# HGRN gates by seven block products, and HGRN scores as packed 64x64 products

## What was changed

**Gates.** Two feature tiles, the two halves of the 1024-long sum and the two halves of the tokens make a product of 2x2 blocks; it is done with Strassen's recursion in the form with seven products (`block_product`, four k-tiles each). Some products take sums as operands: T1 to T4 of the activations, made once on VectorE, and S1 to S4 of the weights, made for each pair of tiles. Products are added in PSUM where that is possible; the rest is summed on VectorE (`mix`), and ScalarE applies Silu afterwards, partly on SBUF.

**Scores.** The 64 level of a tile joins its first 64 tokens with its second 64: one 64x64 product into partitions 0 to 63. In the other five products only the two diagonal 64x64 blocks are wanted; they are made as two products, into partitions 0 to 63 and 64 to 127 of the same 64 columns. So a whole head of 1024 tokens takes 512 columns for each of the six, and there is one round in place of two. VectorE picks five times into `SCH`, a packed tile in the spare end of ring slot 1; ScalarE then places the 64 level and the two halves of `SCH` into `SC` (semaphore `placed`). The state products go into U0. The wait of the forget projection moves from the picks to the last state, and the wait for the value projection with the freeing of the chunk moves behind the transposes. As slot 1 holds `SCH`, only the first chunk of the output projection is loaded ahead.

```diff
+def block_product(nc, out, lhs, rhs, add=False):
+
+    kt = lhs.shape[1]
+    for k in range(kt):
+        last = nc.tensor.matmul(out, lhsT=lhs[:, k, :], rhs=rhs[:, k, :], start=k == 0 and not add,
+                                stop=k == kt - 1, skip_group_check=add)
+    return last
...
 def hgrn_gates(nc, M, W, n0, w_gate, prefetch=()):
...
+            def p1(q):
+                if q % 2 == 0:
+                    W.wait(pe, n0 + q // 2)
+                if q >= 2:
+                    pe.wait_ge(first, q - 1)
+                block_product(nc, banks(q)[0], blocks(q)[0], B11).then_inc(lead, 1)
+
+            p1(0)
+            for q in range(PAIRS):
...
+                if q + 1 < PAIRS:
+                    p1(q + 1)
+                if q >= 2 and q % 2 == 0:
+                    pe.wait_ge(end_d, q)
+                    pe.sem_inc(W.used, 1)
+                pe.wait_ge(w_sums, 4 * q + 2)
+                pe.wait_ge(h_sums, 2)
+                block_product(nc, b, S2, T2).then_inc(mid2, 1)
+                pe.wait_ge(w_sums, 4 * q + 3)
+                pe.wait_ge(h_sums, 3)
+                if q >= 2:
+                    pe.wait_ge(mixed, 5 * (q - 2) + 4)
+                block_product(nc, c, S3, T3).then_inc(mid3, 1)
+                if q >= 2:
+                    pe.wait_ge(mixed, 5 * (q - 2) + 5)
+                block_product(nc, d, S1, T1).then_inc(mid1, 1)
+                pe.wait_ge(kept, q + 1)
+                block_product(nc, a, a12, B21, True).then_inc(end_a, 1)
+                pe.wait_ge(h_sums, 4)
+                pe.wait_ge(mixed, 5 * q + 2)
+                block_product(nc, c, a22, T4, True).then_inc(end_c, 1)
+                pe.wait_ge(w_sums, 4 * q + 4)
+                pe.wait_ge(mixed, 5 * q + 3)
+                block_product(nc, d, S4, B22, True).then_inc(end_d, 1)
...
+                act.wait_ge(end_a, q + 1)
+                nc.scalar.activation(out(q, 0, 0), banks(q)[0], ACT.Silu).then_inc(first, 1)
+                act.wait_ge(mixed, 5 * q + 5)
+                nc.scalar.activation(out(q, 0, 1), out(q, 0, 1), ACT.Silu)
+                nc.scalar.activation(M.zt[:, 2 * q + 1, :], M.zt[:, 2 * q + 1, :], ACT.Silu)
...
+            def weight_sums(q):
+                a11, a12, a21, a22 = blocks(q)
+                S1, S2, S3, S4 = WS[q % 2]
+                if q % 2 == 0:
+                    W.wait(dve, n0 + q // 2)
+                if q >= 2:
+                    dve.wait_ge(end_d, q - 1)
+                tt(S1, a21, a22, ALU.add).then_inc(w_sums, 1)
+                dve.wait_ge(w_sums, 4 * q + 1)
+                tt(S2, S1, a11, ALU.subtract).then_inc(w_sums, 1)
+                tt(S3, a11, a21, ALU.subtract).then_inc(w_sums, 1)
+                dve.wait_ge(w_sums, 4 * q + 2)
+                tt(S4, a12, S2, ALU.subtract).then_inc(w_sums, 1)
+
+            def mix(q):
+                a, b, c, d = banks(q)
+                u2, u3, p1 = MIX[q % 2]
+                dve.wait_ge(kept, q + 1)
+                dve.wait_ge(mid2, q + 1)
+                tt(u2, p1, b, ALU.add).then_inc(mixed, 1)
+                dve.wait_ge(mid3, q + 1)
+                dve.wait_ge(mixed, 5 * q + 1)
+                tt(u3, u2, c, ALU.add).then_inc(mixed, 1)
...
+                dve.wait_ge(end_d, q + 1)
+                tt(out(q, 0, 1), u2, d, ALU.add).then_inc(mixed, 1)
+
+            row_sums()
+            weight_sums(0)
+            row_sums_rest()
+            for q in range(PAIRS):
+                if q + 1 < PAIRS:
+                    weight_sums(q + 1)
+                mix(q)
...
-            def scores(i, c, g, free):
+            def scores(free):
 
                 pairs = [(DK, DQ)] + [(x, x) for x in LEV]
                 for n, (key, query) in enumerate(pairs):
...
+                    for t in range(TT):
+                        lo, hi = (slice(t * P + o.start, t * P + o.stop) for o in HALF)
+                        col = slice(at + HB * t, at + HB * (t + 1))
+                        if n == 1:
+                            last = nc.tensor.matmul(M.ps[HALF[0], unit, col], lhsT=key[:, lo], rhs=query[:, hi],
+                                                    start=True, stop=True)
+                            continue
+                        nc.tensor.matmul(M.ps[HALF[0], unit, col], lhsT=key[:, lo], rhs=query[:, lo],
+                                         start=True, stop=True)
+                        last = nc.tensor.matmul(M.ps[HALF[1], unit, col], lhsT=key[:, hi], rhs=query[:, hi],
+                                                start=True, stop=True)
+                    last.then_inc(s_mm, 1)
...
-                pe.wait_ge(s_cp, h * 6 + 6)
+                pe.wait_ge(placed, h + 1)
...
+                act.wait_ge(s_mm, h * 6 + 2)
+                act_(SC[HALF[0], :, HALF[1]], U1[HALF[0], 512:1024].rearrange("p (a n) -> p a n", a=TT), ACT.Copy)
+                act.wait_ge(s_cp, h * 5 + 5)
+                for o in HALF:
+                    last = act_(SC[o, :, o], SCH[o].rearrange("p (a n) -> p a n", a=TT), ACT.Copy)
+                last.then_inc(placed, 1)
                 act.wait_ge(o_cp, h + 1)
...
-    hgrn_heads(nc, M, W, starts[3], A["hgrn_heads"], prefetch=ahead(starts[4]))
+    hgrn_heads(nc, M, W, starts[3], A["hgrn_heads"], prefetch=ahead(starts[4])[:1])
     M.stage_end()
-    M.sent = {starts[4], starts[4] + 1}
+    M.sent = {starts[4]}
```

More of the change, by code:

```diff
@@ L35 @@
 HB = P // 2
+KEEP = TT * (4 * HB // 2 + HB)
 CHUNK_W = 4096
@@ L103, in level_masks @@
 def level_masks():
-    s = np.arange(P)[:, None]
+    s = np.arange(P)[:, None] % HB
     parts = []
-    for h in HALVES:
-        t = np.array([t for t in range(P) if t % (2 * h) >= h])[None, :]
+    for h in HALVES[1:]:
+        t = np.array([t for t in range(HB) if t % (2 * h) >= h])[None, :]
         parts.append((s // (2 * h) == t // (2 * h)) & (s % (2 * h) < h))
-    t = np.arange(P)[None, :]
+    t = np.arange(HB)[None, :]
     parts.append((s // 4 == t // 4) & (s <= t))
@@ L114, in level_masks @@
     keep = [np.repeat(t != 0, P, 0), np.repeat(t != P - 1, P, 0)]
-    return np.concatenate([np.tile(m, (1, 4)) for m in parts] + keep, 1).astype(np.float32)
+    return np.concatenate([np.tile(m, (1, TT)) for m in parts] + keep, 1).astype(np.float32)
 class Memory:
@@ L648, in _, with blocks, banks, out @@
             link(nc.vector.tensor_scalar(M.oml, M.lb, -1.0, 1.0, ALU.mult, ALU.add))
-def hgrn_gates(nc, M, W, n0, w_gate, prefetch=()):
-    summed, copied = M.semaphore("hgrn_gates_summed"), M.semaphore("hgrn_gates_copied")
+def block_product(nc, out, lhs, rhs, add=False):
[4 more added lines that the diff above has]
+    return last
+def hgrn_gates(nc, M, W, n0, w_gate, prefetch=()):
+    sem = M.semaphore
+    lead, mid2, mid3, mid1 = (sem(f"hgrn_gates_{x}") for x in ("p1", "p6", "p7", "p5"))
+    end_a, end_c, end_d = (sem(f"hgrn_gates_{x}") for x in ("p2_added", "p4_added", "p3_added"))
+    w_sums, h_sums = sem("hgrn_gates_weight_sums"), sem("hgrn_gates_row_sums")
+    mixed, first = sem("hgrn_gates_blocks_summed"), sem("hgrn_gates_first_block_out")
+    kept = sem("hgrn_gates_p1_copied")
+    c = Cut(M.scr[:, :])
+    TS = [c(4 * 512, 4) for _ in range(4)]
+    WS = [[c(4 * P, 4) for _ in range(4)] for _ in range(2)]
+    MIX = [[c(512) for _ in range(3)] for _ in range(2)]
+    B11, B12, B21, B22 = (M.ht[:, k:k + 4, t:t + 512] for k in (0, 4) for t in (0, 512))
+    PAIRS = KI // 2
+    def blocks(q):
+        w = slot_view(M, (n0 + q // 2) % 2, KD, 512)
+        a, b = (slice((2 * (q % 2) + j) * P, (2 * (q % 2) + j + 1) * P) for j in range(2))
+        return w[:, 0:4, a], w[:, 4:8, a], w[:, 0:4, b], w[:, 4:8, b]
+    def banks(q):
+        return [bank(M, 4 * (q % 2) + j) for j in range(4)]
+    def out(q, i, n):
+        return M.zt[:, 2 * q + i, 512 * n:512 * (n + 1)]
     with nc.Block() as block:
@@ L677, in _, with keep_p1 @@
+            pe.wait_ge(end_d, PAIRS)
+            pe.sem_inc(W.used, 1)
         @block.scalar
         def _(act):
-            for u in range(KI):
-                act.wait_ge(summed, u + 1)
-                nc.scalar.activation(M.zt[:, u, :], M.ps[:, u % 4, :], ACT.Silu).then_inc(copied, 1)
+            def keep_p1(q):
+                act.wait_ge(lead, q + 1)
+                if q >= 2:
+                    act.wait_ge(mixed, 5 * (q - 2) + 1)
+                nc.scalar.activation(MIX[q % 2][2], banks(q)[0], ACT.Copy).then_inc(kept, 1)
@@ L801, in square_sum @@
                 last.then_inc(n_mm, 1)
-            def scores(i, c, g, free):
+            def scores(free):
                 pairs = [(DK, DQ)] + [(x, x) for x in LEV]
                 for n, (key, query) in enumerate(pairs):
-                    unit = (3 * g + n // 2 + 1) % 4
+                    unit, at = n // 2 + 1, 512 * (n % 2)
                     if n % 2 == 0:
                         free(n // 2)
[L810 to L816, removed]
+                    for t in range(TT):
```

(5 more changed lines are left out.)

110 lines of the change are left out of this document (62 added, 48 removed).

## The computation

```python
u = h @ w_in
q, fz, i, gate = jnp.split(u, 4, axis=-1)
...
def step(S, xs):
    qc, kc, vc, bc = xs
    diff = bc[:, :, :, None, :] - bc[:, :, None, :, :]
    diff = jnp.where(causal[None, None, :, :, None], diff, -jnp.inf)
    A = jnp.einsum('bhtd,bhsd,bhtsd->bhts', qc, kc, jnp.exp(diff))
    o = (jnp.einsum('bhts,bhsv->bhtv', A, vc)
         + jnp.einsum('bhtd,bhdv->bhtv', qc * jnp.exp(bc), S))
...
return (o * jax.nn.silu(gate)) @ w_out
```

## The kernel as it stood

| | |
|---|---|
| median of 3 runs | 4434.61 us (4434.01 to 4435.58) |
| profiled execution | 4435.22 us, span 4433.4 us |
| PE busy | 3976.7 us, 90% of the span |
| PEld busy | 2527.0 us |
| DVE busy | 1610.6 us, 36% |
| ACT busy | 756.9 us, 17% |
| granted TensorE clock, mean | 0.943 |

### Profiler output for the unedited kernel

The page is one execution under the profiler, slowest core; times in us unless marked ns, Lnnn a source line. Parts: engine busy times, 40 slices in busy tenths (PEclk is TensorE's granted clock), DMA queues, the critical chain, the costliest instruction groups (busy, mean ns, idle before and its releaser), DMA issues. The chain is left out here.

```text
span 4433.4 us, 48172 instructions
## 1 busy us (share of the span) xinstructions
PE 3976.7 (90%) x20982; PEld 2527.0 (57%) x20982; DVE 1610.6 (36%) x2098; ACT 756.9 (17%) x966; POOL 145.6 (3%) x168
## 2 busy tenths in 40 slices
PE   6999999899999999997988986389998947999996
PEld 3444468644667776666874434178887433444442
DVE  2111200101677667765011493855564142000001
ACT  2000000201333334332021005301102010000001
POOL 0000000000000000000000000211110000000000
PEclk9999999999999999998999997579999968999998
DMA  3011010110000000001111111411010144787876
GB/s 126 29 48 38 29 74 35 63 38 29 29 29 29 28 28 28 14 33 58 39 72 57 38 38 34 128 63 38 20 38 30 38 194 179 299 320 295 323 293 226
DMA packets 83371, 393.13 MB, mean 89 GB/s; under 512 B 17936, under 2 KB 45840, under 8 KB 64656
## 3 DMA queue, kind: packets, MB, share of 16 engines
q1 hardware_dynamic: 78608, 374.04, 22.1%
q0 software_dynamic: 4608, 16.78, 1.5%
HBM read 344.13 MB, written 46.66 MB: 88 GB/s over the span
## 5 line engine op out<-in xcount | busy, mean ns | idle before, releaser
L688 PE MATMUL ps<-sb_ht,sb_ring 128*128 128x512 f32 x2176 | 943.3, 594 | 10.5 <-PEq L153 8.1
L688 PEld LDWEIGHTS ps<-sb_ht,sb_ring 128*128 128x128 f32 x2176 | 412.6, 191 | 527.2 <-issue 527.2
L501 PE MATMUL ps<-sb_ring,sb_zt 128*128 128x256 f32 x2048 | 446.8, 381 | 11.6 <-PEq L153 9.7
L384 PE MATMUL ps<-sb_ht,sb_ring 128*128 128x512 f32 x1024 | 441.1, 593 | 3.4 <-PEq L153 2.1
L2286 PE MATMUL ps<-sb_zt,sb_scr 128*128 128x512 f32 x1024 | 442.3, 592 | 1.1 <-ACT sb_scr L2350 1.1
L501 PEld LDWEIGHTS ps<-sb_ring,sb_zt 128*128 128x128 f32 x2048 | 390.8, 191 | 69.1 <-issue 16.1
L384 PEld LDWEIGHTS ps<-sb_ht,sb_ring 128*128 128x128 f32 x1024 | 194.3, 190 | 249.3 <-issue 249.3
L2286 PEld LDWEIGHTS ps<-sb_zt,sb_scr 128*128 128x128 f32 x1024 | 194.6, 190 | 245.6 <-issue 244.3
L2286 PE MATMUL ps<-sb_ring,sb_scr 128*128 128x512 f32 x512 | 228.1, 599 | 13.6 <-DMA sb_ring<-in_expert_gate 8.4
L789 PEld LDWEIGHTS ps<-sb_ring,sb_ht 128*128 128x128 f32 x2048 | 231.2, 192 | 7.6 <-issue 7.6
L789 PE MATMUL ps<-sb_ring,sb_ht 128*128 128x128 f32 x2048 | 231.3, 275 | 0.0
(11 more groups left out here) (332 smaller groups left out, 4395.5 us busy)
## 6 DMA issues: line engine op xcount, KB each, us to landing
sb_ring<-in_expert_gate SPq DMA_DIRECT2D x32, 2048.0 KB, 14.7
sb_zt<-in_expert_up SPq DMA_DIRECT2D x32, 2048.0 KB, 18.2
sb_zt<-in_expert_down SPq DMA_DIRECT2D x32, 2048.0 KB, 8.3
sb_ring<-in_hgrn_heads SPq DMA_DIRECT2D x16, 1536.0 KB, 6.7
sb_ring<-in_pool_in SPq DMA_DIRECT2D x8, 2048.0 KB, 8.5
sb_zt<-rwkv_operands SPq DMA_DIRECT2D x16, 768.0 KB, 5.0
sb_ring<-in_mix_in SPq DMA_DIRECT2D x5, 2048.0 KB, 7.4
sb_scr<-in_x SPq DMA_DIRECT2D x16, 512.0 KB, 6.8
```

The lines of the kernel that those rows point to most:

```text
L384: last = nc.tensor.matmul(M.ps[:, unit % 4, half * 512:(half + 1) * 512], lhsT=w[:, k, m * P:(m + 1) * P], rhs=M.ht[:, k, half * 512:(half ...
L501: last = nc.tensor.matmul(bank(M, u % 8)[:, 0:cols], lhsT=zt[:, k, t * P:(t + 1) * P], rhs=w[:, k, :], start=k == 0, stop=k == kt - 1)
L688: last = nc.tensor.matmul(M.ps[:, unit, half * 512:(half + 1) * 512], lhsT=w[:, k, cols], rhs=M.ht[:, k, half * 512:(half + 1) * 512], sta ...
```

## Expected

TensorE's own instruction time was taken to bound both stages. Gates 27.1, heads 81.1 and mask 0.5 us less sum to 108.7, taking 4435.2 to 4326.5 us; range 4316 to 4336, or 4314 to 4356 with rivals 1 and 2.

## On the chip

Change in run time: -2.6%.

The changed kernel takes 4320.86 us (median; 4319.12 to 4322.01) where the kernel before takes 4434.31 (4432.7 to 4435.58): a ratio of 0.9744, 95% interval 0.9727 to 0.9761, 113.4 us less. The forecast was 4326.5.

What follows compares the result with a forecast made beforehand.

Steps and rivals of the forecast that it cites:

- Bound: In gates and heads, the sum of TensorE's instructions sets the time; other engines cost only where TensorE waits for them.
- Gates: Gates stage: 64 fewer matmul instructions save 27.5 us, drains 1.0, a longer end costs 1.4; 27.1 us less.
- The longer end: End of the gates: one PSUM sum, one more ScalarE pass and a hop after the last product; 1.4 us more.
- Rival 2: Gates: VectorE's sums stall TensorE, losing 3.4 us in each pair and all that stage's gain; 4354 us, chance 0.04.
- Scores: Heads: 176 smaller instructions with both halves at once take 5.6 us, plus 0.2 for switches, against 10.72; 4.9 less a head.
- Rivals 3 to 5: Scores: halves in sequence, loads not overlapped, or drains at half changes; 4401, 4416, 4526 us; chances 0.05, 0.03, 0.04.
- rival 4: Scores: no weight load runs under a product on the same rows; 11.2 us a head, 4416 us, chance 0.03.
- Behind the scores: Heads, after the last pick: two ScalarE copies delay the output products, 0.15 us a head more.
- Rival 1: Heads: the tail behind the scores or VectorE's loop becomes the bound, about 1.2 us a head; 4345 us, chance 0.09.
- Drain: Heads: the value-projection wait moves behind the transposes, removing a drain of 0.34 us each, 5.1 us in all.
- 81.1: Heads stage in total: 16 x (4.9 - 0.15) for scores and tail, plus 5.1 for the drain; 81.1 us less.
- smaller mask: Start of the kernel: a mask a fifteenth smaller to load and cast; 0.5 us less.

Runs made afterwards that it cites:

- E1: The kernel before with only the seven-product gates, scores unchanged; 4402.54 us, ratio 0.9929 to the kernel before.
- E9: The changed kernel with 56 spare sums added on VectorE in the gates, into tiles nothing reads; 4324.37 us, ratio 0.9759.
- E3: The changed kernel with each slot's lower-half score products first, then its upper-half ones, instead of alternating; 4369.84 us, ratio 0.9856.
- E7: The changed kernel with the 64-step level shared by both partition halves and two smaller ScalarE copies for one; 4316.96 us, ratio 0.9730.
- E8: The changed kernel with the upper half's placing copy moved from ScalarE to VectorE, adding one TensorE wait a head; 4330.84 us, ratio 0.9776.
- E4: The changed kernel with the value-projection wait and the chunk's freeing put back ahead of the transposes; 4328.89 us, ratio 0.9765.
- E11: The changed kernel run again as it is; 4322.50 us, ratio 0.9750.
- E2: The changed kernel with the gates of before, so the scores' change alone; 4383.87 us, ratio 0.9890.
- E5: The changed kernel with 24 unused products ahead of the gates, putting its head loop 96 places later; 4367.97 us, ratio 0.9854.
- E12: E10 with one TensorE wait in the gates issued once, for the first pair of blocks only; 4312.52 us, ratio 0.9728.
- E6: The kernel of E2 with 40 unused products ahead of the gates, putting its head loop 160 places later; 4367.36 us, ratio 0.9851.
- E10: The changed kernel with the edits of E7 and E8 together and one semaphore for both placing copies; 4319.13 us, ratio 0.9747.

## Afterwards

### Why the prediction was right, and where it was off

- **Bound.** TensorE's own instructions set the time of both stages before and after; no wait of more than 0.3 us came in.
- **Gates, 27.1 forecast, 27.5 measured** (E1 30 by medians, 24 to 38 by its interval). The 448 matmul instructions stand 0.428 to 0.431 us apart but for six spacings at the start (0.99, four of 0.85, one of 0.69; granted clock 0.50 until 851, as in the kernel before), and no product waits for a sum. The longer end is there: the last PSUM sum at 1041.82, ScalarE at 1042.54, the heads' first product at 1044.87. Rival 2 fell with E9.
- **Scores, 4.9 less a head forecast, 4.98 measured.** The two halves run at once, which E3 took away and E7 extended. Rivals 3 to 5 needed 10.3, 11.2 or 18.3 us of scores; there are 5.74, switches included. For rival 4, loads of 0.14 us start every 0.06 us under products of the same rows and the same half. The rule of the Trainium skill on which it was weighed ("TensorE: Matmul & The Clock Gate", Part 3) does not hold for these rows.
- **Behind the scores, 0.15 more a head forecast.** The fifteenth head, behind whose output nothing is projected and which so has no drain, went from 37.38 to 32.63: 4.75, where its scores gave 4.98. (At its end TensorE waits 15.9 us for VectorE, before and after alike.) That makes 0.23; in the head above, the first state product stands 2.66 us behind the scores' end (L1013, 1473.25), against 2.44 before. TensorE waits 0.28 us for the copies (0.4 forecast). The forecast took the second of the two to be the step that decides; E8 removed it and got 0.13 of it back. Rival 1 fell: VectorE keeps 2.62 us.
- **Drain, mis-sized:** 0.34 us of idle time was its price. The difference between a full head (60.96 to 55.75, 5.2) and the fifteenth (4.75) is 0.45, and E4 lost 0.5 to 0.6 by putting it back. The three drains of the gates show the same in the kernel before:

```profile
904.80 3.67 PE L688 MATMUL ps<-sb_ht,sb_ring 128*128 128x512 f32 x8 [0.31 <-PE ps L688]
```

The idle time is 0.31 us, but this instruction starts 0.90 behind the one ahead of it and the next 0.50 behind it, where 0.429 is usual: 0.54 a drain, 1.6 for the three where 1.0 was put. A drain costs more than the row's idle time.

- **What else makes 84.3 of 81.1.** Fourteen periods give 72.5, the fifteenth 4.75, the last head 4.9, the stage's start 0.5. The remaining 1.7 are no work of the change: behind the last head, the norm product (four instructions of 512 columns) took 3.65 us before and 1.96 after, in stretches of 17.7 to 19.3 us with a granted clock of 0.80 and 0.87. The first row is of before, the second of after:

```profile
2070.03 3.65 PE L799 MATMUL ps<-sb_scr,sb_con 128*128 128x512 f32 x4 [2.50 <-ACT sb_scr L940]
```
```profile
1959.62 1.96 PE L939 MATMUL ps<-sb_scr,sb_con 128*128 128x512 f32 x4 [2.50 <-ACT sb_scr L1089]
```

It changes from run to run: 3.20 us in E11, 1.95 in E1. The 0.5 us of the smaller mask can't be told: the gates' first product starts anywhere between 843.4 (E2) and 848.2 us (E1).

- **What the prediction did not see.** It counted the instructions that TensorE executes and not the length of its loop. The change makes the loop 312 instructions longer, and by E2 and E5 some 34 to 37 us of the 84 hang on where it lies, more than the whole stated range. That it came out well is luck, no merit of the argument: the shorter code of the gates put the loop where it fits, and an end four places later (E8) loses two back edges.

### What to carry to other kernels

Products with few output columns pay when neighbours write different column halves of the array: price them by the pair, and order them so that halves alternate. Sums that replace products are free while the engine that makes them has time to spare; look at the first pair, where nothing runs ahead. A loop that nearly fills an engine's kept code should be counted in instructions and placed: a gain in its body can be lost at its back edge, and a gap "issue" behind a back edge with more packets in the instruction queue tells it.

### What the runs showed of the hardware that was not expected

Where TensorE's loop over the heads lies, and what it costs (places counted from the start of TensorE's program):

| kernel | loop, places | blocks of 256 | packets | late heads in the loop |
|---|---|---|---|---|
| before | 7721 to 9134 | 6 | 127 | none |
| E1 | 7625 to 9038 | 7 | 126 | none |
| changed, E3, E4, E7, E9, E11 | 7945 to 9670 | 7 | 130 | none |
| E12 | 7938 to 9665 | 7 | 130 | none |
| E6 | 8201 to 9926 | 7 | 131 | none |
| E10 | 7945 to 9672 | 7 | 139 | 1 of 5 |
| E8 | 7947 to 9674 | 7 | 148 | 2 of 5 |
| E2, E5 | 8041 to 9766 | 8 | 175 | 5 of 5 |

A lost back edge brings nine packets and 4 to 8 us, part of it at the lower clock. Seven blocks are kept and eight are not; but E8 and E10 (one profile each) lie in seven by this count, and lose some of their back edges, with an end two or four places past that of the five kernels (six profiles) of one row that lose none. So the count's origin may not be that of the blocks, or the fetch runs some way ahead of the instruction. The origin alone would make them lose all five, as E2 does, or none; what decides there stays open. The Trainium skill ("Runtime: NRT & Kernel Launch", "Instruction fetch mechanics") gives TensorE room for 2048 instructions, refilled in blocks of 16 KB, and says that a taken branch to a target outside the current window of two pages waits for a fetch. The packets of 16 KB and the gaps at the back edge agree with it. The window of two does not: loops of six and seven blocks go round without a late head (126 to 131 packets in all). Of the eight blocks that 2048 instructions make, a loop can here use seven.
